# Second projection: the token tiles' turns spread one behind each tile's value products

### What is the reference?

```python
h = rms_norm(x, norm_mix_pre)          # x is the first block's output, rms-normed with final_g
proj = h @ w_in                        # 1024 x 4096
q, k, v, u, gates = jnp.split(proj, splits, axis=-1)   # v: 512 columns, the "values"
```

### Which lines change?

TensorE's program turns one tile behind each tile's value products, and the eighth in the middle of the sixth's instead of the fifth's. Written T for a turn and V for a tile's value products, the order was T0 T1 V0 T2 V1 T3 T4 V2 T5 V3 T6 V4 (T7 within) V5 V6 V7, and becomes T0 T1 V0 T2 V1 T3 V2 T4 V3 T5 V4 T6 V5 (T7 within) V6 V7. The programs of the other engines stay as they are.

```diff
-            turned_behind = {0: (2,), 1: (3, 4), 2: (5,), 3: (6,)}
+            turned_behind = {0: (2,), 1: (3,), 2: (4,), 3: (5,), 4: (6,)}
+            turned_within = {5: TT - 1}
             for t in range(2):
                 turn(t)
             for t in range(TT):
-                values(t, between=TT - 1 if t == 4 else None)
+                values(t, between=turned_within.get(t))
                 for late in turned_behind.get(t, ()):
                     turn(late)
```

### What does the profiler show before the change?

One profiled execution on the slowest core, in us unless ns is written; L12 is line 12 of the kernel. 1 busy time (PEld: TensorE's weight loads), 2 busy tenths in 40 slices (PEclk: granted clock), 3 DMA queues, 4 the chain that ended last, 5 costly groups with the idle time before them and its releaser, 6 DMA issues. The chain is left out here.

```text
span 2425.5 us, 28709 instructions
## 1 busy us (share of the span) xinstructions
PE 2309.6 (95%) x10892; PEld 1757.3 (72%) x10892; DVE 1759.6 (73%) x1970; ACT 1141.9 (47%) x1413; POOL 394.4 (16%) x276
## 2 busy tenths in 40 slices
PE   7999999959999999996999999999989999998998
PEld 6777566836666666665878886677868888887887
DVE  5552587368999998887874445745689999887877
ACT  4221123227777777776534436812354443433434
POOL 3110100011222322221030001300023323310000
PEclk8999999969999999998999999999989999999999
DMA  5112033369999999996423324042212322317784
GB/s 171 48 44 73 18 119 139 134 237 337 379 372 372 367 362 372 367 351 225 145 96 113 131 72 154 2 174 104 79 52 87 96 78 87 94 46 248 233 290 157
DMA packets 212721, 426.00 MB, mean 176 GB/s; under 512 B 19478, under 2 KB 124950, under 8 KB 196200
## 3 DMA queue, kind: packets, MB, share of 16 engines
q1 hardware_dynamic: 203368, 407.35, 47.0%
q0 software_dynamic: 9216, 16.81, 3.0%
HBM read 373.48 MB, written 59.76 MB: 179 GB/s over the span
## 5 line engine op out<-in xcount | busy, mean ns | idle before, releaser
L143 PE MATMUL up_ps<-blocks_high,up_operand_high 128*128 128x512 f32 x616 | 240.9, 391 | 3.3 <-PEq L3324 3.3
L145 PE MATMUL up_ps<-blocks_high,up_operand_rest 128*128 128x512 f32 x616 | 240.6, 391 | 0.0
L1524 DVE TENSOR_TENSOR expert_rest<-expert_early_raw,expert_high 128x2048 fp32r<-128x2048 f32 x75 | 170.7, 2290 | 22.6 <-ACT expert_high L1518 21.8
L1961 POOL DMA_INDIRECT mixed_residual<-y_rows,row_ids x32 | 104.1, 3254 | 425.0 <-DVE y_rows L1904 425.0
L1518 ACT ACTIVATE expert_high<-expert_early_raw 128x2048 fp32r<-128x2048 f32 x75 | 143.3, 1913 | 25.3 <-DMA expert_early_raw<-in_w_up_dram 9.8
L1524 DVE TENSOR_TENSOR expert_rest<-expert_raw,expert_high 128x2048 fp32r<-128x2048 f32 x60 | 136.4, 2290 | 21.8 <-ACT expert_high L1518 21.4
L3790 DVE TENSOR_TENSOR up_operand_rest<-res,up_operand_high 128x512 fp32r<-128x512 f32 x152 | 141.7, 943 | 3.4 <-ACT up_operand_high L3746 3.4
L1524 DVE TENSOR_TENSOR expert_rest<-res,expert_high 128x2048 fp32r<-128x2048 f32 x57 | 129.6, 2290 | 18.0 <-ACT expert_high L1518 17.7
L2812 DVE TENSOR_TENSOR second_op_rest<-res,second_op_high 128x512 fp32r<-128x512 f32 x98 | 74.3, 761 | 94.0 <-ACT second_op_high L2620 94.0
L144 PE MATMUL up_ps<-plain_blocks_rest,up_operand_high 128*128 128x512 f32 x352 | 137.9, 392 | 0.0
L143 PEld LDWEIGHTS up_ps<-blocks_high,up_operand_high 128*128 128x128 f32 x616 | 116.3, 189 | 27.9 <-issue 3.6
(11 more groups left out here) (504 smaller groups left out, 6097.7 us busy)
## 6 DMA issues: line engine op xcount, KB each, us to landing
expert_early_raw<-in_w_gate_dram SPq DMA_DIRECT2D x27, 1024.0 KB, 24.8
expert_early_raw<-in_w_up_dram SPq DMA_DIRECT2D x24, 1024.0 KB, 23.0
expert_early_raw<-in_w_down_dram SPq DMA_DIRECT2D x24, 1024.0 KB, 25.1
expert_raw<-in_w_down_dram SPq DMA_DIRECT2D x22, 1024.0 KB, 24.0
res<-in_w_up_dram SPq DMA_DIRECT2D x88, 256.0 KB, 3.9
expert_raw<-in_w_up_dram SPq DMA_DIRECT2D x21, 1024.0 KB, 24.3
res<-in_w_gate_dram SPq DMA_DIRECT2D x20, 1024.0 KB, 25.3
res<-gated_products SPq DMA_DIRECT2D x77, 256.0 KB, 3.0
```

Of the source, the lines that this page charges most:

```text
L143: nc.tensor.matmul(out, w_high, x_high, start=start, stop=False, skip_group_check=goes_on)
L145: return nc.tensor.matmul(out, w_rest, x_high, start=False, stop=stop, skip_group_check=goes_on)
L1524: self.nc.vector.tensor_tensor(self.rest_part[:, s, :], self.raw[n % RAW_SLOTS], self.high_part[:, s, :].bitcast(F32), ALU.subtract).then_ ...
L1961: pool.indirect_dma_start(m.mixed_dram, bass.IndirectOffsetOnAxis(ap=ids, axis=0), y[:, s, :], None, bounds_check=SEQ - 1, oob_is_err=Fals ...
```

### What were the times without the change?

| what | before |
|---|---|
| median of 3 executions | 2429.93 us (2427.37 to 2431.07) |
| the profiled execution, its own time | 2427.47 us |
| its span in the trace | 2425.5 us |
| TensorE busy | 2309.6 us, 95% |
| VectorE busy | 1759.6 us, 73% |
| ScalarE busy | 1141.9 us, 47% |
| 1138.8 to 1189.0 us (values and turns): TensorE, VectorE, ScalarE busy | 50.20, 43.13, 27.61 us of 50.20 |
| 1189.0 to 1196.0 us: the same | 5.95, 6.97, 6.74 us of 7.00 |
| 1196.0 to 1260.0 us: the same | 64.00, 48.99, 25.12 us of 64.00 |

### Did it help?

The edit hardly moved the run time (+0.25%).

The changed kernel took 2435.4 us (median of 10 executions, 2433.92 to 2440.07), beside 2430.5 us of the kernel before on the same chip (10, 2427.33 to 2432.32): a ratio of 1.0025, 95% interval 1.0016 to 1.0035. It is slower by 4.9 us. Timed again on another chip it took 2436.6 us beside 2430.25 us, ratio 1.0027 (1.0018 to 1.0036).

A forecast was written before the change was run, and what follows sets the result against it. It took TensorE as this stage's limit, with VectorE's serial chain setting the end; 4.9 us of later start plus 1.6 us of clock loss made 6.5 us, so 2436.4 us, between 2433.2 and 2439.2.

The forecast's parts named there:

- The eighth turn starts 5.3 us later: On TensorE, tile 7's turn comes one value product later, 5.3 us, since its own short wait falls away.
- VectorE's chain behind that turn is serial and sets when the first mixed product can start, 4.9 us later: VectorE's sums, differences and rest parts after tile 7's turn: shifted 5.3 us, less 0.48 us idle, delaying that product 4.9 us.
- TensorE idles about 6 us: Before the first mixed product, TensorE was to idle about 6 us, having waited 1.05 us there before the change.
- With 2 chances in 3 TensorE's clock halves behind the idle and costs 2.5 us, 1.6 us on average: Behind the idle before the first mixed product: half clock, 2.5 us lost, as after the down projection's wait; 1.6 us average.
- The way to no loss, later waits absorb the shift: TensorE's later load-set waits, 2.4 us before branch weights and 5.2 us before down projection, absorb the shift: 2431 us.

### Why was the prediction right, and which of its terms were off?

The main cause of the loss is the place of the eighth tile's turn. On it hangs VectorE's chain of sums and rest parts, and on the end of that chain the first product on a mixed block, one that VectorE sums from other blocks. Moving that turn alone from the fifth tile's value products into the sixth's made the kernel 1.0034 times as slow (1.0022 to 1.0046, 2438.1 against 2430.1 us) and gave the same 5.95 us of TensorE's idle before that product as the whole change; moving tile 4's turn alone, so that it is turned with tile 5's behind the third's products and not with tile 3's behind the second's, gave 1.0001 (0.9992 to 1.0010). Times below count from the third tile's turn, as what lies ahead of it varies by microseconds from trace to trace.

- The prediction was 2436.4 us, between 2433.2 and 2439.2; measured were 2435.4 us beside 2430.5, and 2436.6 beside 2430.25 in a second timing. The way was right and one term was too small. That 2436.4 lies between the two medians is in part luck: the traces' sum, 7.4 us, put on 2430.5 would have been 2437.9.
- *The eighth turn starts 5.3 us later*: 29.0 us after the third tile's turn instead of 23.6, so 5.35 us.
- *VectorE's chain behind that turn is serial and sets when the first mixed product can start, 4.9 us later*: it did, by 4.7 us. The prediction's subtraction is off by a tenth, as 5.3 less 0.48 is 4.8, and so is its average for the clock, as 2/3 of 2.5 is 1.7; the two cancel in its sum. VectorE needed 20.9 us from the eighth tile's rest part to the first block's rest part before and 20.3 us after, so the chain shortened by 0.6 us, where the prediction took off 0.48 us of waiting. When the eighth tile was turned half a tile's products earlier than in the change, TensorE's idle shrank by 2.47 us, nearly all of the 2.7 us of the products skipped: the wait follows the turn.
- *TensorE idles about 6 us*: 5.95.
- *With 2 chances in 3 TensorE's clock halves behind the idle and costs 2.5 us, 1.6 us on average*: this is the term that was mis-sized. It was taken as a chance, but both profiles of the change, that with the eighth turn alone moved and that with the idle cut to 3.48 us all show the granted clock at 0.50 for some 5.4 us. In the change's trace it costs 2.7 us: the three mixed products take 10.95 us to the next product's start instead of 8.28. With the wait filled by 25 small matmuls, which end just before the product can start, the clock stayed at 1.00 and the products took 8.25 us. So the sum by the traces is 4.7 + 2.7 = 7.4 us where the prediction had 4.9 + 1.6 = 6.5.
- *The way to no loss, later waits absorb the shift*: they did not. TensorE's waits of 2.4 us before the branch weights and 5.2 us before the down projection are the same after, and from the first product behind the mixed ones to the end it is 1221.5 us before and 1221.4 after. So these waits moved along with TensorE's own progress.

What stays open: the medians give 4.9 and 6.4 us and the traces 7.4 in this stage. The first turn's start varies by 5 us between traces, ahead of all that was changed; what comes behind the stage varies between 1220.1 and 1223.0 us in the eight traces; and the 95% intervals of the two timings reach from 3.9 to 8.8 us. The runs don't tell whether some executions escape part of the loss or take part of it back. Nor does timing show the clock's part by itself: with the wait filled by 25 small matmuls, 2436.59 us or 1.0026 (1.0017 to 1.0036), against 2436.6 us or 1.0027 for the change in the same rounds. In the trace of that kernel, counted from the third tile's turn, 2.7 us less than the change's first trace behind the mixed products were 2.0 us less at the end of the span. That part rests on the traces of this stage.

### What carries over to other kernels?

Two orders of work on a busy engine can differ in time though they hold the same work: look for the piece on which another engine's serial chain starts, here the last of eight turns, and keep that early, whatever the order of the rest. Then count the clock with the wait: behind idles of 3.48 and 5.95 us the matmuls ran at half rate for some 5.4 us here, which added 2.5 to 2.9 us to the wait.

### What did the runs show of the hardware that was not expected?

The clock's fall cost 2.7 us behind 3.48 us of idle and 2.5 to 2.9 us behind 5.95 us, so a shorter wait didn't make it cheaper, while behind 1.05 us the clock stayed at full. And a plain matmul of two 128 by 128 operands of 32 bits, put in to fill that wait, shows as two instructions: 56 of them as 112 in 12.67 us, 0.11 us each, where a turn's eight transposes of the same size stand as eight, 0.79 us from the first to the next product. A filling of 56, sized by the turns at 5.6 us, was therefore more than twice as long as meant, and held the first mixed product up for 6.5 us beyond the 5.95 us of wait that it was to fill; that kernel took 2440.0 us beside 2430.09.
